# Right-hand side of a chunked delta-rule recurrence: two runs of products joined into one, with the state and the decayed keys copied into its operands

## The chip, the core and the metric

The kernel runs on one core of one Trainium2 chip. The metric is the device time of one execution in microseconds (us); lower is better. The five engines of the core run their own instruction streams and meet at semaphores: TensorE (PE in the profile, its weight loads PEld), VectorE (DVE), ScalarE (ACT), GpSimd (POOL) and SyncE (SP, which here only starts transfers).

## What is computed

One decoder layer for a prompt of 528 tokens (16 meta tokens and 512 more) and 8 sample tokens: a combined projection, a branch with the RWKV-7 recurrence, a branch with retention, gates, an output projection, and a mixture of 16 experts. The change touches only the recurrence. Cut to it, the reference reads:

```python
def step(S, inp):                       # per head, S is 64 x 64
    r_t, w_t, k_t, v_t, kk_t, a_t = inp
    sa = jnp.einsum('bhvk,bhk->bhv', S, -kk_t)
    S = (S * w_t[:, :, None, :]
         + sa[..., None] * (kk_t * a_t)[:, :, None, :]
         + v_t[..., None] * k_t[:, :, None, :])
    y = jnp.einsum('bhvk,bhk->bhv', S, r_t)
    return S, y
s_end, ys = lax.scan(step, s0, xs)
```

There are 8 heads of 64 channels. The kernel holds them as 4 pairs (index `p`), the two heads of a pair (index `s`) on partitions 0 to 63 and 64 to 127.

## The kernel before

The prompt's 528 positions are cut into 9 chunks: eight of 64 positions and a last one of 16. Inside a chunk the vectors `sa` of all positions solve a triangular system, and what a chunk hands on is the state `st`. Every chunk `c` runs through the same steps, named `wk_...` in a list that `order()` writes out by hand; each engine walks the same list and takes from it what is its own, in order:

- `wk_a`: TensorE makes the tables of key products; VectorE masks them into `ak[c % 2]` in two pieces, first the strictly lower one (under the step `wk_a`), later the other one (under the step `wk_m`).
- `wk_k`: TensorE transposes the values and the keys of the chunk; ScalarE copies the values into one half of the rows of `vals[c % 2]` (for head `s` the half `1 - s`) and the keys into `keys[c % 2]`.
- `wk_r`: TensorE makes the right-hand side in two runs of eight products. The first (line 1696 of the profile) multiplies the masked table by `vals`, over 128 rows; the other half of the rows of `vals` must be zero then. The second (line 1701) adds the decayed keys `ar` times the state `st`, over 64 rows. ScalarE copies the sum into `rr`.
- `wk_sa`, `wk_y`, `wk_sb`: the solve, half a chunk at a time. `wk_y` multiplies the lower left block of the masked table by the first half of the result. ScalarE writes the results into the zeroed half of the rows of `vals`.
- `wk_s`: TensorE makes the new state's products (line 1741) and the outputs (lines 1747 and 1752); VectorE then adds and scales the state in two operations and raises `s_st`.

GpSimd zeroes the half of `vals` of a chunk as soon as the outputs of the chunk two before are made (line 1346), and between these memsets starts the few small transfers of the sample tokens.

The steps of neighbouring chunks are laced into five bursts per chunk, and between two bursts stand pieces of other products (the gate and branch projections, lines 1418 and 1441), which are there to keep TensorE at work while the other engines pass results on. `take(1)` puts one such piece in; the list `between[i]` holds steps that are put in one by one behind the pieces after burst `i`. The pieces' results are read out of two psum banks by ScalarE or VectorE, and a piece of a new product can start only when its bank was read out (`s_free`).

In each burst the order on TensorE is fixed: burst 0 of a chunk holds one step of the triangular inverse (`wk_t`), one of its other half (`wk_x`), `wk_r` and then the transposes `wk_k` of the next chunk (lines 1652 and 1655); burst 3 ends with the tables `wk_a` of the next chunk (line 1623); burst 4 ends with `wk_s`. Three pieces stand behind each burst, two where the recurrence begins and behind the last bursts.

On ScalarE and VectorE nearly every operation is issued through a helper, so most of ScalarE's rows carry line 1921 and most of VectorE's lines 2171 and 2174. A product of fp32 operands stands as two matmul instructions in the profile: eight products are 16 rows.

## Time and profile before

| | |
|---|---|
| median of 3 runs | 784.97 us (782.35 to 786.86) |
| the profiled execution | 785.65 us, span of the profile 783.8 us |
| TensorE busy | 748.3 us, 95% |
| VectorE, ScalarE, GpSimd busy | 428.4, 209.4, 50.0 us |
| granted TensorE clock, mean | 0.984 of 2.4 GHz |

The span is the time from the first to the last instruction of the profiled execution. A row of a timeline gives the start in us from the beginning of the span, the length in us (of all instructions merged in the row), the engine, the source line, the operation, what it writes and reads, and in brackets how long the engine had been idle and what released it. The recurrence lies between 290 and 515 us.

### The profile page before, as it was taken

The numbers are of one execution on the slowest core, as the hardware profiler recorded it, in microseconds if no ns is written. First come the engines' busy times: TensorE is split into PE (matmuls) and PEld (weight loads), VectorE is DVE, ScalarE is ACT, GpSimd is POOL, SyncE is SP. The second block draws the span as 40 slices with busy tenths as digits, with TensorE's granted clock in tenths as the row PEclk, the third lists the DMA queues.
The fourth block names the chain that finished last, engine by engine and source line by source line (L and its number), as shares of the span: only waits on it lengthen the run. The fifth ranks groups of instructions, "written<-read, shape, count | busy, mean of one in ns | idle before, by whom it ended". The sixth has DMA issues, their size and how long they took to land.

```text
span 783.8 us, 20001 instructions
## 1 busy us (share of the span) xinstructions
PE 748.3 (95%) x8472; PEld 533.0 (68%) x8472; DVE 428.4 (55%) x862; ACT 209.4 (27%) x491; POOL 50.0 (6%) x70
## 2 busy tenths in 40 slices
PE   7999899999999989999999999999999689999995
PEld 5887677787778767778887878778888533333331
DVE  5966667788778674756555655355214432112146
ACT  4222222254524213212212233210031401111135
POOL 0000000000000000010000000000000011221221
PEclk9999999999999999999999999999999779999998
DMA  9552432532211101112441102083935689999956
GB/s 325 187 211 89 149 124 82 196 111 69 94 55 55 55 29 58 45 53 60 123 138 57 57 29 84 2 309 141 402 118 209 220 318 404 397 393 388 389 205 226
DMA packets 38135, 130.44 MB, mean 166 GB/s; under 512 B 6267, under 2 KB 16763, under 8 KB 33184
## 3 DMA queue, kind: packets, MB, share of 16 engines
q1 hardware_dynamic: 32544, 115.07, 39.4%
q0 software_dynamic: 5504, 14.10, 6.1%
q8 instruction: 68, 1.11, 0.6%
q14 instruction: 19, 0.16, 0.1%
HBM read 111.13 MB, written 18.66 MB: 166 GB/s over the span
## 4 chain that ended last, share of the span: by engine, by line
PE 87%; DVE 6%; DMA 3%; issue 2%; ACT 1%; SPq 0%; POOL 0%; POOLq 0%; DVEq 0%; ACTq 0%
PE psum L1460 21%; PE psum L1822 11%; PE psum L2771 11%; PE psum L1441 11%; PE psum L2805 5%; DVE arena L2171 4%; PE psum L1418 3%; PE psum L1393 2%; PE psum L1405 2%; PE psum L2751 1%; PE psum L1667 1%; PE psum L1681 1%; PE psum L1583 1%; PE psum L1623 1%; DMA u_rows<-arena 1%
## 5 line engine op out<-in xcount | busy, mean ns | idle before, releaser
L2171 DVE TENSOR_TENSOR arena<-arena 128x268 f32<-128x268 f32 (+13 forms) x322 | 176.4, 548 | 51.1 <-ACT arena L1921 28.7
L1460 PE MATMUL psum<-arena 128*128 128x268 f32 x784 | 188.3, 392 | 0.0
L1460 PEld LDWEIGHTS psum<-arena 128*128 128x128 f32 x784 | 145.3, 189 | 33.3 <-issue 6.7
L1921 ACT ACTIVATE arena<-psum 128x268 f32<-128x268 f32 (+7 forms) x207 | 83.2, 411 | 302.2 <-PE psum L1460 138.5
L1441 PE MATMUL psum<-arena 128*128 128x260 f32 x392 | 97.4, 393 | 0.9 <-DVE arena L2171 0.6
L2171 DVE TENSOR_TENSOR arena<-psum,arena 128x256 f32<-128x256 f32 (+7 forms) x151 | 60.4, 405 | 59.6 <-PE psum L1681 14.4
L1822 PE MATMUL psum<-arena 128*128 128x260 f32 x384 | 88.3, 384 | 1.5 <-DVE arena L2171 0.8
L2771 PE MATMUL psum<-arena 128*32 128x512 f32 (+1 forms) x640 | 86.8, 605 | 0.5 <-DVE arena L2936 0.3
L1441 PEld LDWEIGHTS psum<-arena 128*128 128x128 f32 x392 | 71.3, 190 | 16.4 <-issue 4.1
L1822 PEld LDWEIGHTS psum<-arena 128*128 128x128 f32 x384 | 71.1, 189 | 15.6 <-DVE arena L2174 2.1
L2936 DVE TENSOR_TENSOR arena<-psum,arena 128x256 f32<-128x256 f32 (+2 forms) x38 | 24.2, 662 | 103.2 <-ACT arena L2840 84.6
L1921 ACT ACTIVATE arena<-arena 128x260 f32<-128x260 f32 (+11 forms) x121 | 49.2, 452 | 89.9 <-PE psum L1834 57.7
L2771 PEld LDWEIGHTS psum<-arena 128*32 128x32 f32 (+1 forms) x640 | 25.5, 117 | 58.3 <-issue 57.7
L2174 DVE SCALAR_TENSOR_TENSOR arena<-arena 128x536 f32<-128x536 f32 (+9 forms) x77 | 48.8, 634 | 7.3 <-ACT arena L1921 3.2
L2805 PE MATMUL psum<-arena 128*32 128x512 f32 (+1 forms) x288 | 40.2, 595 | 0.0
L2174 DVE SCALAR_TENSOR_TENSOR arena<-psum,arena 128x260 f32<-128x260 f32 (+2 forms) x23 | 10.1, 441 | 45.7 <-PE psum L1822 40.2
L1418 PE MATMUL psum<-arena 128*128 128x260 f32 x128 | 31.5, 389 | 0.0
L2171 DVE TENSOR_TENSOR arena<-arena,psum 128x260 f32<-128x260 f32 (+4 forms) x35 | 17.6, 514 | 22.7 <-PE psum L1441 19.0
L2174 DVE SCALAR_TENSOR_TENSOR arena<-arena,psum 128x260 f32<-128x260 f32 x32 | 13.7, 427 | 24.8 <-PE psum L1418 15.1
L1346 POOL MEMSET arena<- 64x256 f32 (+1 forms) x18 | 5.6, 312 | 334.3 <-PE psum L1752 201.6
L1418 PEld LDWEIGHTS psum<-arena 128*128 128x128 f32 x128 | 23.2, 189 | 4.5 <-issue 0.4
L2840 ACT ACTIVATE arena<-psum 128x256 f32<-128x256 f32 x12 | 4.6, 386 | 79.5 <-PE psum L2771 79.5
(235 smaller groups left out, 692.9 us busy)
## 6 DMA issues: line engine op xcount, KB each, us to landing
arena<-in_w_gu SPq DMA_DIRECT2D x16, 2048.0 KB, 19.7
arena<-in_w_in SPq DMA_DIRECT2D x45, 512.0 KB, 4.4
arena<-in_w_dn SPq DMA_DIRECT2D x16, 1024.0 KB, 17.0
arena<-in_w_out SPq DMA_DIRECT2D x2, 2048.0 KB, 15.2
arena<-in_x SPq DMA_DIRECT2D x8, 268.0 KB, 5.5
arena<-arena SPq DMA_DIRECT2D x16, 134.0 KB, 4.5
arena<-in_x SPq DMA_DIRECT2D x1, 2144.0 KB, 15.6
arena<-arena SPq DMA_DIRECT2D x4, 520.0 KB, 6.6
```

Of the source, the lines that this page charges most:

```text
L1393: last = mm(ps, wt[:, i, k, :], xg[:, k, cols(hf)], start=(k == 0), stop=(k == KD - 1))
L1405: last = mm(ps, fill_in(0)[side][:, k // 2, k % 2, :], u[:, k, cols2(hf)], start=(k == 0), stop=(k == KD - 1))
L1418: last = mm(ps, bb_tile(m)[:, k, :], ret_o[:, k, cols2(hf)], start=(k == 0), stop=(k == NP - 1))
L1441: last = mm(ps, w[:, k // 2, k % 2, :], x[:, k, :], start=(k == 0 and i in (0, 1, 3)), stop=(k == KD // 2 - 1), skip_group_check=i not in ...
L1460: last = mm(ps, w[:, k, :], x[:, k, :], start=(k == 0 and i in (0, 1, 3)), stop=(k == KD // 2 - 1), skip_group_check=i not in (0, 1, 3))
L1822: last = mm(ps, w[:, k, :], x[:, k, cols2(hf)], start=(k == 0), stop=(k == nk - 1))
L1921: run(nc.scalar.activation(out, in_, fn, **kw), s)
L2171: run(v.tensor_tensor(out, a, b, op), s)
L2174: run(v.scalar_tensor_tensor(out, a, sc_, b, op0, op1), s)
L2771: last = mm(bank(2 + i % 2)[part], ue[:, i % 2, k, part], w_gu[x % NWE][:, k, :], start=(k == 0), stop=(k == KD - 1))
L2805: last = mm(bank(down_bank(e) + q)[part], hht(e)[:, f, part], w_dn[x % NWE][:, f, 512 * q:512 * q + 512], start=(f == 0), stop=(f == 1))
L2936: v.tensor_tensor(out, x, y, op).then_inc(s, 1)
```

## The change

The first run of `wk_r` multiplied zeros over half of its rows. These rows now carry the second run's operands: ScalarE copies the state into the half of `vals` that was zeroed (step `wk_v`), and the decayed keys into the matching rows of the masked table (step `wk_l`). What stood in those rows of the table is still needed by `wk_y`, so ScalarE first copies the block that `wk_y` reads into a tile of its own, `below` (step `wk_b`), which lies on a constant that is no longer used. The second run of `wk_r` and GpSimd's memsets of `vals` go; one memset of `keys` is added for the last, short chunk. TensorE waits in `wk_r` for the copies (`s_kq`) where it waited for the state, the mask and the memset.

```diff
@@ order() @@
-                   of(c + 1, ("wk_m",)) + prep(c + 3, ("wk_p", 0), ("wk_p", 1)),
-                   prep(c + 3, ("wk_p", 2), ("wk_p", 3)) + so[2:3]]
+                   of(c + 1, ("wk_b",), ("wk_m",), ("wk_l",)) + prep(c + 3, ("wk_p", 0), ("wk_p", 1)),
+                   of(c + 1, ("wk_v",)) + prep(c + 3, ("wk_p", 2), ("wk_p", 3)) + so[2:3]]
@@ tiles @@
+        below = at(NP * H, NP, H, start=CON["reset"][0])
@@ GpSimd @@
-                if c < 2:
-                    job_done(pool, ("j_w", len(PAIRS) - 1, SEVEN - 1))
-                else:
+                if CHUNKS[c][1] < C:
                     pool.wait_ge(s_ps, 2 * c - 2)
-                for s in range(2):
-                    x = half(s, C) if CHUNKS[c][1] == C else slice(0, P)
-                    nc.gpsimd.memset(vals[c % 2][x, :, s, :], 0.0).then_inc(s_zero, 1)
-                pool.wait_ge(s_zero, 2 * c + 2)
+                    nc.gpsimd.memset(keys[c % 2], 0.0).then_inc(s_zero, 1)
+                    pool.wait_ge(s_zero, 1)
@@ TensorE @@
                 elif kind == "wk_r":
                     c = step[1]
                     q = c % 2
-                    pe.wait_ge(s_st, c + 1)
                     pe.wait_ge(s_toks, 2 * c + 2)
-                    pe.wait_ge(s_tri, TRI[("wk_a", c)])
                     if c:
                         pe.wait_ge(s_y, c)
-                    pe.wait_ge(s_zero, 2 * c + 2)
+                    pe.wait_ge(s_kq, 2 * RH + 4 * (c + 1))
                     for p in range(NP):
                         for s in range(2):
                             _, w, _, part = wk(c, s)
-                            mm(psum[part, 3072 + 64 * p:3072 + 64 * p + 64], ak[q][:, p, s, 0, 0:w], vals[q][:, p, s, :],
-                               start=(p == 0), stop=False, skip_group_check=True)
-                    for p in range(NP):
-                        for s in range(2):
-                            _, w, full, part = wk(c, s)
-                            last = mm(psum[part, 3072 + 64 * p:3072 + 64 * p + 64], ar[c % 3][full, p, 0, 0:w], st[full, p, :],
-                                      start=False, stop=True, skip_group_check=True)
+                            last = mm(psum[part, 3072 + 64 * p:3072 + 64 * p + 64], ak[q][:, p, s, 0, 0:w], vals[q][:, p, s, :],
+                                      start=True, stop=True)
                     last.then_inc(s_psa, 1)
...
-                            last = mm(psum[64 * s + H:64 * s + 64, 1536 + 64 * p:1536 + 64 * p + 64], ak[c % 2][g, p, s, 0, H:C],
+                            last = mm(psum[64 * s + H:64 * s + 64, 1536 + 64 * p:1536 + 64 * p + 64], below[g, p, :],
@@ ScalarE @@
+                elif kind == "wk_b" and CHUNKS[step[1]][1] > H:
+                    c = step[1]
+                    act.wait_ge(s_tri, TRI[("wk_a", c)])
+                    if c:
+                        act.wait_ge(s_py, c)
+                    for s in range(2):
+                        f(below[half(s, H)], ak[c % 2][half(s, H), :, s, 0, H:C])
+                elif kind == "wk_l":
+                    c = step[1]
+                    w = CHUNKS[c][1]
+                    act.wait_ge(s_tri, TRI[("wk_a", c)])
+                    act.wait_ge(s_ab, c + 1)
+                    for s in range(2):
+                        f(ak[c % 2][half(s, C), :, s, 0, 0:w], ar[c % 3][half(s, C), :, 0, 0:w], s=s_kq)
+                elif kind == "wk_v":
+                    c = step[1]
+                    act.wait_ge(s_st, c + 1)
+                    if c >= 2:
+                        act.wait_ge(s_ps, 2 * c - 2)
+                    else:
+                        job_done(act, ("j_w", len(PAIRS) - 1, SEVEN - 1))
+                    for s in range(2):
+                        f(vals[c % 2][half(s, C), :, s, :], st[half(s, C)], s=s_kq)
```

How this stands in the engines' streams is shown at three places. On TensorE, burst 0 of chunk 4, from the inverse's step to the transposes of chunk 5. Before (1667 is the inverse, 1696 and 1701 the two runs of the right-hand side, 1652 and 1655 the transposes, 1441 a piece):

```order
L1667 MATMUL psum<-arena 32x32 [waits s_xl,s_tt]
L1667 MATMUL psum<-arena 32x32 x15
L1696 MATMUL psum<-arena 64x64 [waits s_y,s_tri,s_zero,s_toks,s_st]
L1696 MATMUL psum<-arena 64x64 x7
L1701 MATMUL psum<-arena 64x64 x8
L1652 MATMUL psum<-arena 64x128 [waits s_y1,s_tri,s_ab]
L1652 MATMUL psum<-arena 64x128 x3
L1655 MATMUL psum<-arena 128x128 x4
```

On TensorE at the same place, after the change (1664 was 1667, 1691 was 1696, 1649 and 1652 are the transposes):

```order
L1664 MATMUL psum<-arena 32x32 [waits s_xl,s_tt]
L1664 MATMUL psum<-arena 32x32 x15
L1691 MATMUL psum<-arena 64x64 [waits s_kq,s_y,s_toks]
L1691 MATMUL psum<-arena 64x64 x7
L1649 MATMUL psum<-arena 64x128 [waits s_y1,s_tri,s_ab]
L1649 MATMUL psum<-arena 64x128 x3
L1652 MATMUL psum<-arena 128x128 x4
```

The second run is gone, and the first one waits for ScalarE's copies instead of the state, the mask and the memset.

On ScalarE, from the end of burst 2 of chunk 3 to the right-hand side of chunk 4. Before (2084 writes the solve's results into `vals`, `s_ps` releases the outputs' copy, `s_psa` that of the right-hand side):

```order
L1921 ACTIVATE arena<-arena 128x4 [waits s_st,s_ab,s_act]
L1921 ACTIVATE arena<-arena 128x4x64
L1921 ACTIVATE arena<-arena 128x256
L2084 ACTIVATE arena<-psum 32x4x64 [waits s_psa]
L2084 ACTIVATE arena<-psum 32x4x64
L1921 ACTIVATE arena<-psum 128x4x64 [waits s_ps,s_act]
L1921 ACTIVATE arena<-psum 128x256 [waits s_psa]
```

On ScalarE at the same place, after the change (lines moved: 2097 was 2084, 1911 was 1921):

```order
L1911 ACTIVATE arena<-arena 128x4 [waits s_st,s_ab,s_act]
L1911 ACTIVATE arena<-arena 128x4x64
L1911 ACTIVATE arena<-arena 128x256
L2097 ACTIVATE arena<-psum 32x4x64 [waits s_psa]
L2097 ACTIVATE arena<-psum 32x4x64
L1911 ACTIVATE arena<-arena 32x128 [waits s_py,s_tri,s_act]
L1911 ACTIVATE arena<-arena 32x128 [waits s_act]
L1911 ACTIVATE arena<-arena 64x4x64 [waits s_ab,s_tri,s_act]
L1911 ACTIVATE arena<-arena 64x4x64
L1911 ACTIVATE arena<-psum 128x4x64 [waits s_ps]
L1911 ACTIVATE arena<-arena 64x4x64 [waits s_ps,s_st]
L1911 ACTIVATE arena<-arena 64x4x64
```

Two copies of 32x128 (`wk_b`) and two of 64x256 (`wk_l`) stand behind the mask's semaphore `s_tri`, and two more of 64x256 (`wk_v`) between the outputs' copy and the right-hand side's, behind the state's semaphore `s_st`.

On VectorE, the list in `between[3]` is longer by two, so that the steps in it come a piece later. Around the tables of chunk 3, before (128x8x64 are the two masks, `s_pab` releases the first; the last two rows prepare a later chunk):

```order
L2171 TENSOR_TENSOR arena<-psum,arena 128x8x64 [waits s_ps,s_pab,s_xl]
L2171 TENSOR_TENSOR arena<-psum,arena 128x8x64 [waits s_tri]
L2171 TENSOR_TENSOR arena<-arena 128x512 [waits s_tri]
L2171 TENSOR_TENSOR arena<-arena 64x4x64 [waits s_px,s_pab,s_e,s_sum0]
L2171 TENSOR_TENSOR arena<-arena 64x4x64 [waits s_dve]
```

On VectorE at the same place, after the change:

```order
L2184 TENSOR_TENSOR arena<-psum,arena 128x8x64 [waits s_ps,s_pab,s_xl]
L2184 TENSOR_TENSOR arena<-arena 128x512 [waits s_tri]
L2184 TENSOR_TENSOR arena<-psum,arena 128x8x64 [waits s_sum0]
L2184 TENSOR_TENSOR arena<-arena 64x4x64 [waits s_px,s_pab,s_e,s_tri]
L2184 TENSOR_TENSOR arena<-arena 64x4x64 [waits s_dve]
```

The second mask moved behind a sum of weights (128x512) that the pieces need; the first mask, which the new copies wait for, keeps its place.

## Rows read from the trace of the kernel before

**Rows 1.** The page: busy time of each engine, and the chain by engine.
```profile
PE 748.3 (95%) x8472; PEld 533.0 (68%) x8472; DVE 428.4 (55%) x862; ACT 209.4 (27%) x491; POOL 50.0 (6%) x70
...
PE 87%; DVE 6%; DMA 3%; issue 2%; ACT 1%; SPq 0%; POOL 0%; POOLq 0%; DVEq 0%; ACTq 0%
```

**Rows 2.** Windows: length, busy us of PE, PEld, DVE, ACT, POOL, clock, DMA share, GB/s.
```profile
290.00:515.00 225.00, 219.50 (x4837) 176.12 (x4838) 127.24 (x286) 58.97 (x152) 10.49 (x26) 0.99 0.22 66
515.00:783.80 268.80, 249.20 (x1685) 136.26 (x1683) 90.30 (x224) 56.16 (x102) 33.50 (x28) 0.96 0.78 297
```

**Rows 3.** Waits, 290 to 520 us: who waited for whom, us in total, times, longest.
```profile
POOL arena L1346 <- PE psum L1752: 201.6, 7, 60.4
...
ACT arena L1921 <- PE psum L1752: 37.9, 9, 6.8
ACT arena L1921 <- PE psum L1701: 32.3, 9, 4.8
```

**Rows 4.** Groups of PE by line, 290 to 515 us: busy us, mean ns, idle before.
```profile
L1701 PE MATMUL psum<-arena 64*64 64x64 f32 (+1 forms) x144 | 6.5, 228 | 1.6 <-issue 1.6
...
L1696 PE MATMUL psum<-arena 128*64 128x64 f32 (+1 forms) x144 | 6.1, 226 | 0.0
```

**Rows 5.** Timeline, end of chunk 3 to the transposes of chunk 5.
```profile
394.45 0.69 PE L1741 MATMUL psum<-arena 128*64 128x64 f32 x16
...
394.97 0.64 PE L1747 MATMUL psum<-arena 128*64 128x64 f32 x16
...
395.54 0.68 PE L1752 MATMUL psum<-arena 64*64 64x64 f32 x16
...
396.15 2.90 PE L1418 MATMUL psum<-arena 128*128 128x260 f32 x12
396.32 0.39 ACT L1921 ACTIVATE arena<-psum 128x256 f32<-128x256 f32 x1 [5.89 <-PE psum L1752]
...
396.79 0.43 DVE L2171 TENSOR_TENSOR arena<-arena 128x256 f32<-128x256 f32 x1
...
399.72 0.69 PE L1696 MATMUL psum<-arena 128*64 128x64 f32 x16
...
400.34 0.68 PE L1701 MATMUL psum<-arena 64*64 64x64 f32 x16
...
400.95 0.63 PE L1652 MATMUL psum<-arena 128*64 128x128 f32 x4
...
401.41 0.60 PE L1655 MATMUL psum<-arena 128*128 128x128 f32 x4
...
401.67 0.79 ACT L2063 ACTIVATE arena<-psum 64x256 f32<-64x256 f32 x2 [0.22 <-PE psum L1652]
...
401.85 0.82 PE L1441 MATMUL psum<-arena 128*128 128x260 f32 x3
```

**Rows 6.** Timeline, end of chunk 7 to the right-hand side of the last chunk.
```profile
501.42 2.02 PE L1441 MATMUL psum<-arena 128*128 128x260 f32 x8
...
502.06 0.43 DVE L2171 TENSOR_TENSOR arena<-arena 128x256 f32<-128x256 f32 x1
...
503.37 0.63 PE L1696 MATMUL psum<-arena 128*16 128x64 f32 x16
...
503.92 0.63 PE L1701 MATMUL psum<-arena 64*16 64x64 f32 x16
504.48 1.61 PEld L1441 LDWEIGHTS psum<-arena 128*128 128x128 f32 x8
```

**Rows 7.** Groups of ACT by shape, 290 to 515 us: busy us, mean ns, idle before.
```profile
L2084 ACT ACTIVATE arena<-psum 32x256 f32<-32x256 f32 x32 | 12.2, 380 | 37.6 <-PE psum L1730 22.9 <-PE psum L1711 14.3
...
L1921 ACT ACTIVATE arena<-psum 128x512 f32<-128x512 f32 x7 | 4.1, 581 | 0.1
```

**Rows 8.** Timeline, tables of chunk 3: mask, bank readings, the next pieces.
```profile
365.62 1.42 DVE L2171 TENSOR_TENSOR arena<-psum,arena 128x512 f32<-128x512 f32 x2 [1.09 <-PE psum L1623]
366.69 0.39 ACT L1921 ACTIVATE arena<-psum 128x260 f32<-128x260 f32 x1 [1.44 <-PE psum L1441]
366.97 0.41 ACT L1921 ACTIVATE arena<-arena 128x260 f32<-128x260 f32 x1
...
368.38 0.39 ACT L1921 ACTIVATE arena<-psum 128x260 f32<-128x260 f32 x1 [1.00 <-PE psum L1441]
...
370.96 0.49 PE L1441 MATMUL psum<-arena 128*128 128x260 f32 x1
```

**Rows 9.** Chain in time order, 290 to 346 us: pauses for which nothing shows.
```profile
292.10 1.58 issue
...
343.19 1.14 issue
```

More of the change, by code:

```diff
@@ L2056, in _ @@
                     if CHUNKS[c][1] < C:
[L2057 removed]
+                        act.wait_ge(s_zero, 1)
                     w = CHUNKS[c][1]
```

1 line of the change is left out of this document (removed).

## The prediction

> **What bounds the kernel now.** I read the page first: engine totals, then the chain that ended last. TensorE is busy for 748.3 of 783.8 us and holds 87% of the chain, VectorE 6%, transfers 3%, and no other engine more than 1% [rows 1]. An average over stages can mislead, so the second view is the windows. In the recurrence, 290 to 515 us, TensorE is busy for 219.5 of 225.0 us at a granted clock of 0.99, its 2.4 GHz level, VectorE for 127.2 and ScalarE for 59.0 [rows 2]. The reader should see two things: a microsecond of TensorE work taken out here is a microsecond of the chain, unless a wait takes its place, and ScalarE is idle for about 166 us, so it has room for more work if that work comes in time. The third view, the waits, says whom the passive engines wait for: GpSimd's memsets wait 201.6 us for TensorE's line 1752, ScalarE 37.9 us for the same line and 32.3 us for line 1701, the run that the change removes [rows 3]. They wait for TensorE, not the other way round.
>
> After 515 us the transfers carry 297 GB/s with a DMA share of 0.78 [rows 2]. I asked whether they would keep the end where it is. They would not: in the code the loads of that stage are started behind the recurrence's last state (`s_st`) and behind later products, so they begin as much earlier as TensorE gets there, and the chain stays TensorE's.
>
> **The second run of the right-hand side.** It is 144 matmul rows, nine chunks of 16 [rows 4]. What a run costs is not the length of its rows, since they overlap, but the time from its start to the next line's start: line 1701 starts at 400.34 and the transposes at 400.95, 0.61 us [rows 5]. The same step reads 0.61 or 0.62 in chunks 1 to 7; in the short last chunk it is 503.92 to 504.48, 0.56 us [rows 6]. In chunk 0 a pause falls into the run [rows 9]; without the pause I count it as 0.61. So 8 x 0.61 + 0.56 = 5.44 us go. Nothing else on TensorE stands beside it, so all of it lies on the chain.
>
> **What the first run becomes.** Its products keep their shape: 128 rows were streamed before too, half of them zeros. Each product now opens and closes its own sum; the state's products at line 1741 do so already and are no slower: 394.45 to 394.97, 0.52 us, against 0.62 for line 1696 (399.72 to 400.34) [rows 5]. One unknown is here. Line 1741 is followed by a line of its own tile form, 128*64; line 1696 is followed by another form, 64*64, and lasts 0.10 us longer. So a change of form seems to cost about 0.10 us, and the run that goes takes two changes with it and puts one back, or none if the transposes count as the same form. Bounds: 0, or 8 x 0.10 = 0.8 us more gain (the last chunk has no transposes behind it). I take 0: the transposes' two lines are 128*64 and 128*128 by the record, yet from the first to the second it is 0.46 us (400.95 to 401.41) and from the second to the piece 0.44 (401.41 to 401.85) [rows 5], so no change shows between them, and the first behaves like the wide form.
>
> The Trainium skill, page "TensorEngine Tiling (Array Packing)", section "Tiling Modes", says that changing the tiling mode drains TensorE while a change of tile inside a mode does not. By that, and with transposes in the right-hand side's mode, the sum would be the larger one; the 0.10 us in rows 5 agrees with the drain, and no row here shows the transposes behind that run.
>
> The same page's section "Overview" gives a contraction of 64 rows or less up to twice the speed, which speaks against this change: the run that goes would be the cheap one. The rows do not bear it out, 0.61 us for the 64-row run against 0.62 for the 128-row run [rows 5].
>
> **The state's copies, and the wait they add.** Before, TensorE waited in `wk_r` for the state; now it waits for two copies that start when the state is ready. In chunk 3 the state's products and the outputs end at 396.15, and VectorE's second operation ends at 396.79 + 0.43 = 397.22, which is 1.07 us later. A pair of copies of 64x256 takes 0.79 us [rows 5]; the source is SBUF instead of psum, for which the nearest rows are 0.38 us each for 32x256 and 0.58 for 128x512 [rows 7], so a pair lies between 0.76 and 1.16. ScalarE may first read out one piece (0.39 us, ready about 1 us after the outputs). The copies then end 1.9 to 2.6 us after the outputs. TensorE reaches `wk_r` at 399.72, 3.57 us after them [rows 5]: the cover is three pieces and two steps of the inverse, and 1.0 to 1.7 us of it is left. The other chunks have 3.4 us or more, but for the last: only two pieces stand there. Its state is ready at 502.06 + 0.43 = 502.49 and TensorE arrives at 503.37 [rows 6]; the copies end at 502.53 + 0.79 = 503.32 by the pair's row, or 503.69 by the far bound. The wait added is 0 to 0.35 us, once; I take 0.1. Behind the waiting TensorE stand only the pieces and the solve of the last chunk.
>
> **The tables' copies.** `wk_b` and `wk_l` make ScalarE wait for VectorE's first mask. For `wk_b` no row has its shape; 32x256 at 0.38 [rows 7] bounds each from above, so two cost at most 0.76 and `wk_l` 0.79. What is queued behind them are bank readings for the pieces, and those release TensorE. Around chunk 3's tables the mask starts at 365.62 and ends about 0.7 later, and ScalarE reads banks at 366.69 and 368.38 [rows 8]. With the copies in between (the first reading, `wk_b` to 367.84, the operation of 0.41 that was at 366.97 to 368.25, `wk_l` to 369.04), the second reading starts at 369.0 instead of 368.4 and ends at 369.4. TensorE opens the next piece at 370.96 [rows 8]. The delay of 0.6 us has 1.5 us of cover, and I cost it at nothing. Around the tables of chunk 4 ScalarE does not read a bank at all: it had been idle for 5.89 us when the outputs came [rows 5]. If the cover were gone, the piece would start late by the whole overrun.
>
> **VectorE and GpSimd.** VectorE gets the same instructions in another order: the second mask and a later chunk's first preparations come one piece later. Their readers stand in the next burst or later, and the first mask and the state keep their places. Bounds: a gain of 0.1 us per chunk, where a sum of weights comes earlier, to a loss of 0.2, from VectorE's 127 of 225 us busy [rows 2]; I take 0. GpSimd loses memsets that nobody waited for long (its own wait was 201.6 us [rows 3]), and the sample tokens' transfers behind them go out earlier; at nothing.
>
> **The sum.** 785.65 - 5.44 + 0.1 = 780.3 us for the profiled execution, which lies 0.68 us above the median of the runs. Against that median, 784.97 - 5.34 = 779.6 us.
>
> **What moves for no reason of the change.** In the chain two pauses of 1.58 and 1.14 us stand in TensorE's stream with nothing that the profile shows [rows 9]. Thirty-two of TensorE's instructions per chunk go, so such pauses may fall elsewhere, vanish or double: 1.6 us either way.
>
> **Rivals.** *More than that.* The form change goes too (0.8 us) and the 1.58 us pause in chunk 0, which sits in the very run that goes, goes with it: 779.6 - 0.8 - 1.6 = 777.2. For it: the pause's place [rows 9]. Against it: if the pause comes from outside the run, it stays and meets the next line. *The time is given back.* The pauses come again for the same sum (1.58 + 1.14 = 2.7), and the readings behind the tables' copies overrun their cover by 0.2 us in eight chunks (1.6): 779.6 + 4.3 = 783.9. It needs the copies to be a third dearer than their rows, and VectorE late with the mask. *Slower.* ScalarE stands in line: the copies wait for the mask and then the state, and each wait holds back a bank reading that TensorE needs. From the numbers above this decides where ScalarE is held more than 1.5 us longer than I count. If VectorE comes to the mask behind two or three of its long operations and ScalarE is held 3.3 us, TensorE loses 1.8 us in each of eight chunks, 14.4 in all: 779.6 + 14.4 = 794.0. Against it: in chunk 3 the mask started 1.09 us after VectorE had gone idle, waiting for TensorE [rows 8]. *The cheap run.* If the 64-row run cost half, by the page's rule as a mechanism of this array, 2.7 us would go: 782.3, no measurable change; the starts of the lines contradict it.
>
> **How the numbers follow.** A measurement of this kernel can tell about 0.5%, or 3.9 us. Chances: my forecast 0.52 (777.8 to 781.0), more than that 0.22, given back 0.14, the cheap run 0.03, slower 0.09. Faster by over 0.5% (below 781.0): 0.52 + 0.22 = 0.74; within: 0.14 + 0.03 = 0.17; slower: 0.09. The range leaves out the slower case and the outer half of the given-back one: down to 779.6 - 0.8 - 1.6 = 777.2, less 0.4 for the copies' gains in VectorE's order, 776.8; up to 779.6 + 1.6 for the pauses, + 0.25 for the last chunk's far bound, + 1.6 for overrun readings, 783.0.
>
> **What would show it.** Lines 1696 and 1701 should be one line of 144 rows; from its start to the transposes' start 0.5 to 0.65 us; from the outputs' end to that start still about 3.5 us in chunks 1 to 7. The waits should show no row of TensorE waiting for ScalarE beyond 0.4 us. ScalarE's busy time should rise by about 18 x 0.79 + 16 x 0.35, some 20 us less overlaps, to at most 230. It is wrong if TensorE's busy time falls by 5 us and the span does not: then the waits name the engine that took it.

## The result, and the profile after

The changed kernel takes 773.31 us (median of 4 runs, 772.76 to 774.01) against 784.54 us for the kernel before (4 runs, 782.35 to 786.86) in the same comparison: a ratio of 0.985 with a 95% interval of 0.982 to 0.988. The prediction was 779.6 us, 776.8 to 783.0. The direction is right, the size is wrong: 11.2 us came where 5.3 were forecast, and the time lies below the range.

The page of the changed kernel, to be held against [rows 1] (busy us, share of the span; the chain by engine; the queue that brings instructions, packets and MB):

```profile
span 771.9 us, 19753 instructions
PE 740.1 (96%) x8328; PEld 527.0 (68%) x8328; DVE 428.4 (56%) x862; ACT 229.5 (30%) x543; POOL 45.3 (6%) x53
...
q8 instruction: 67, 1.10, 0.6%
...
PE 86%; DVE 5%; DMA 4%; issue 2%; ACT 1%; POOL 0%; SPq 0%; POOLq 0%; DVEq 0%; ACTq 0%
```

TensorE is still the bound. Its 144 matmul rows of the second run are gone (8472 to 8328), but its busy time fell by 8.2 us, more than that run's 5.4; the span fell by 11.9. ScalarE went up by the 20 us that were worked out. So the question is where the other 6 us come from.

The waits of TensorE (who waited for whom: us in total, times, longest):

```profile
PE psum L2764 <- DMA arena<-u_rows,ids: 4.2, 1, 4.2
...
PE psum L1652 <- issue: 1.1, 1, 1.1
...
PE psum L1675 <- issue: 0.5, 1, 0.5
```

In the recurrence TensorE waits for ScalarE once, 0.4 us in line 1812, and the kernel before has the same wait in line 1822; none is new, as forecast. In place of pauses of 1.58 and 1.14 us [rows 9], and of two shorter ones of 0.58 and 0.40 us, there is one of 1.08 and one of 0.47.

The steps of the change themselves, first in a whole chunk. Timeline from chunk 3's outputs to the transposes behind the right-hand side (start, length, engine, line; in brackets the idle time before), against [rows 5]:

```profile
387.79 0.64 PE L1737 MATMUL psum<-arena 128*64 128x64 f32 x16
388.35 0.68 PE L1742 MATMUL psum<-arena 64*64 64x64 f32 x16
388.96 2.90 PE L1415 MATMUL psum<-arena 128*128 128x260 f32 x12
...
389.61 0.43 DVE L2184 TENSOR_TENSOR arena<-arena 128x256 f32<-128x256 f32 x1
390.07 0.86 ACT L1911 ACTIVATE arena<-arena 64x256 f32<-64x256 f32 x2 [0.60 <-DVE arena L2184]
...
392.48 0.69 PE L1691 MATMUL psum<-arena 128*64 128x64 f32 x16
393.09 0.63 PE L1649 MATMUL psum<-arena 128*64 128x128 f32 x4
```

The one run starts at 392.48 and the transposes at 393.09: 0.61 us, where two runs took 1.23. The state's two copies (390.07 to 390.93) end 1.55 us before TensorE arrives, 3.52 us after the outputs. In the last, short chunk the cover is thinner, as the prediction said ([rows 6] are the same steps before):

```profile
491.39 0.43 DVE L2184 TENSOR_TENSOR arena<-arena 128x256 f32<-128x256 f32 x1
491.85 0.86 ACT L1911 ACTIVATE arena<-arena 64x256 f32<-64x256 f32 x2 [0.60 <-DVE arena L2184]
...
492.86 0.63 PE L1691 MATMUL psum<-arena 128*16 128x64 f32 x16
493.42 1.80 PE L1438 MATMUL psum<-arena 128*128 128x260 f32 x7
```

The copies end at 492.71 and TensorE starts at 492.86. From the start of the state's products to this start it is 3.81 us here (489.05 to 492.86) against 3.65 before (499.72 to 503.37): a wait of 0.16 us, once.

The tables' copies, against [rows 8], with everything 6.55 us earlier at this place:

```profile
360.13 0.39 ACT L1911 ACTIVATE arena<-psum 128x260 f32<-128x260 f32 x1 [1.44 <-PE psum L1438]
360.41 1.84 ACT L1911 ACTIVATE arena<-arena 32x128 f32<-32x128 f32 x5
...
362.28 0.39 ACT L1911 ACTIVATE arena<-psum 128x260 f32<-128x260 f32 x1
...
364.40 0.93 PE L1438 MATMUL psum<-arena 128*128 128x260 f32 x3
```

The five merged operations hold ScalarE from 360.41 on; the second bank reading starts at 362.28 where 368.38 - 6.55 = 361.83 would be undisturbed. It is 0.45 us late, and the piece that it releases is not late at all (370.96 - 6.55 = 364.41).

The rest of the difference lies elsewhere. Laying the two traces side by side, start by start, the changed kernel is ahead by 1.49 us when the first right-hand side starts (289.56 against 291.05, before anything that the change touches on TensorE), by 10.51 when the last one starts (492.86 against 503.37), by 11.07 behind the recurrence, and by 12.08 behind the wait for `u_rows` in the experts' stage. Of the 1.49 us, 0.9 arise in the first products: twelve matmuls of one line take 5.50 us before and 4.46 after. The trace's record of the granted clock, at its 2.4 GHz level, begins at 10.5 us in the one and at 8.4 us in the other; ahead of it a matmul of that line takes 0.45 us, behind it 0.22. Inside the recurrence the gain grows by 0.61 at each right-hand side, and jumps at a few other places.

### The profile page after: what moved, and what is told of

The parts are those of the page before. It is cut to its first block, busy times and chain, and to the rows that moved or that the text cites. A ratio compares the mean times of both kernels' runs of the same rounds, so it can differ in the third digit from the quotient of the medians.

```text
span 771.9 us, 19753 instructions
## 1 busy us (share of the span) xinstructions
PE 740.1 (96%) x8328; PEld 527.0 (68%) x8328; DVE 428.4 (56%) x862; ACT 229.5 (30%) x543; POOL 45.3 (6%) x53
## 4 chain that ended last, share of the span: by engine, by line
PE 86%; DVE 5%; DMA 4%; issue 2%; ACT 1%; POOL 0%; SPq 0%; POOLq 0%; DVEq 0%; ACTq 0%
PE psum L1457 23%; PE psum L1812 11%; PE psum L1438 11%; PE psum L2784 9%; PE psum L2818 4%; PE psum L1415 4%; DVE arena L2184 3%; PE psum L1402 2%; PE psum L1390 2%; PE psum L1664 1%; PE psum L2764 1%; PE psum L1678 1%; PE psum L1580 1%; PE psum L1675 1%; DMA u_rows<-arena 1%
## 5 line engine op out<-in xcount | busy, mean ns | idle before, releaser
L1911 ACT ACTIVATE arena<-arena 64x256 f32<-64x256 f32 (+11 forms) x173 | 69.0, 430 | 104.1 <-PE psum L1824 57.7
L2784 PEld LDWEIGHTS psum<-arena 128*32 128x32 f32 (+1 forms) x640 | 25.4, 117 | 58.2 <-issue 57.6
L2818 PEld LDWEIGHTS psum<-arena 128*32 128x32 f32 (+1 forms) x288 | 10.8, 115 | 21.3 <-issue 21.3
```

The source lines that it names most:

```text
L1911: run(nc.scalar.activation(out, in_, fn, **kw), s)
L2784: last = mm(bank(2 + i % 2)[part], ue[:, i % 2, k, part], w_gu[x % NWE][:, k, :], start=(k == 0), stop=(k == KD - 1))
L2818: last = mm(bank(down_bank(e) + q)[part], hht(e)[:, f, part], w_dn[x % NWE][:, f, 512 * q:512 * q + 512], start=(f == 0), stop=(f == 1))
```

## What the jumps are: pauses at the edges of instruction packets

The largest jump is in chunk 0. Timeline of TensorE in the kernel before:

```profile
291.66 0.44 PE L1701 MATMUL psum<-arena 64*64 64x64 f32 x7
293.68 0.66 PE L1701 MATMUL psum<-arena 64*64 64x64 f32 x9 [1.58 <-issue]
294.27 1.06 PE L1652 MATMUL psum<-arena 128*64 128x128 f32 x4
...
299.30 0.45 PE L1678 MATMUL psum<-arena 32*32 32x32 f32 x32
```

and in the changed kernel:

```profile
289.56 0.69 PE L1691 MATMUL psum<-arena 128*64 128x64 f32 x16
290.18 0.63 PE L1649 MATMUL psum<-arena 128*64 128x128 f32 x4
290.65 0.49 PE L1652 MATMUL psum<-arena 128*128 128x128 f32 x3
292.22 0.27 PE L1652 MATMUL psum<-arena 128*128 128x128 f32 x1 [1.08 <-issue]
```

The pause stood inside the run that goes, yet it did not go. It stands behind the same number of matmuls from the start of the right-hand side in both kernels: 16 + 7 = 23 before, 16 + 4 + 3 = 23 after. So it belongs to a place in the instruction stream, not to an operation. Counting matmuls from one pause to the next shows which place. Windows of TensorE from pause to pause (us, busy, and in brackets the matmuls), first of before, then of after:

```profile
293.60:311.90 18.30, 17.75 (x377) 0.91 0.21 61
311.95:344.25 32.30, 30.91 (x754) 1.00 0.14 44
344.30:416.12 71.82, 70.88 (x1762) 1.00 0.35 102
```

```profile
292.15:331.25 39.10, 38.41 (x880) 1.00 0.21 63
```

377, 754, 1762 and 880 are 3, 6, 14 and 7 times 125.7 to 125.9. The page has the same number in another form: the instruction queue brought 67 packets in 1.10 MB, 16 KB each, for 8328 matmuls and as many weight loads, so some 125 matmuls to a packet. The Trainium skill, page "Advanced Engine Details and Errata", section "ISA Cache", gives 16 KB or 256 instructions as the line size of that cache. The trace agrees: 126 matmuls with a weight load each are 252, and with the waits TensorE has 17488 rows before and 17191 after, for 68 and 67 packets, 257 to a packet.

In the transfers' view a packet comes just ahead of each of these pauses. The kernel before, 290.9 to 292.4 us (GB/s in 40 slices, then the queue):

```profile
GB/s 0 0 0 437 0 0 0 0 0 0 0 0 0 0 0 0 0 0 0 0 0 0 0 0 0 0 0 0 0 0 0 0 0 0 0 0 0 0 0 0
...
q8 instruction: 1, 0.02, 5.4%
```

It is the only transfer in that stretch: it starts at 291.04 and ends at 292.33. TensorE stops at 292.10 and goes on at 293.68, 1.35 us behind the landing. At the other three pauses of this trace the packet had landed 0.2 to 0.9 us before TensorE stopped, and it went on 1.3 to 1.5 us behind the landing. The bursts of small products use a packet up fastest: the 87 matmuls in the last 1.8 us before this pause are two thirds of one (first row of the windows below). Whether the bursts outrun the supply, or the packets come late, can be read from all the traces together, further below; no run here slowed a burst down to test it.

A pause can cost more than its length. Windows of the kernel before (length, busy us of PE, PEld, DVE, ACT, POOL, then the granted clock):

```profile
290.30:292.10 1.80, 1.77 (x87) 1.53 (x88) 1.72 (x3) 0.00 (x0) 0.00 (x0) 1.00 0.04 9
292.10:293.68 1.58, 0.00 (x1) 0.00 (x0) 1.48 (x4) 0.00 (x0) 0.00 (x0) 1.00 0.00 0
293.68:297.10 3.42, 3.42 (x20) 2.98 (x20) 1.49 (x7) 2.03 (x5) 0.00 (x0) 0.51 0.02 7
297.20:299.30 2.10, 2.10 (x11) 1.51 (x9) 0.69 (x1) 0.39 (x1) 0.00 (x0) 1.00 0.00 0
```

Behind the pause TensorE's granted clock is at half, 1.2 GHz, for 3.4 us. From the transposes' start to line 1678 that makes 5.03 us (294.27 to 299.30); the same stretch without it takes 3.63 us in a later profile of the changed kernel (290.71 to 294.34), so 1.4 us more; and the nine matmuls left of the run took 0.59 us (293.68 to 294.27), where nine of sixteen at 0.61 are 0.34. Together the half clock cost 1.65 us.

So the profiled pair parts like this: 5.44 us for nine runs, less 0.16 for the last chunk's wait; 3.70 us of pauses in the recurrence before (1.58, 0.58, 1.14, 0.40) against 1.55 after, 2.15; 1.65 for the clock; 1.49 before the first right-hand side; 1.0 at the wait for `u_rows`. That is 11.6 of 11.9. What of this the change makes, and what would be otherwise in the next execution or with the packets' edges elsewhere, no pair of profiles can tell.

## Experiments

Theory A, supply: the run that goes is worth its own 5.4 us, and the rest is TensorE's supply of instructions, pauses at packets' edges that fell elsewhere. Theory B: other parts of the change (copies, VectorE's order, GpSimd's missing memsets) carry the rest.

**Idle instructions that were none.** The first three kernels were to shift the packets' edges by idle instructions:

```
             mm = nc.tensor.matmul
+            for _ in range(64):          # 128, 192
+                pe.nop(nofuse=True)
```

> The kernel before with 64 idle instructions put at the head of TensorE's stream, where TensorE waits some 5 us for its first transfer; nothing else is changed. Two theories of the 6 us beyond the forecast. Theory A, supply: TensorE's instructions come in packets of 16 KB (the instruction queue of the profile), and the pauses marked issue (1.58, 0.58, 1.14, 0.40 us in the recurrence) stand where a packet was used up before the next had come; the change took 1.2 packets of instructions out and moved the places. By A 64 instructions move them too: the pause at 292.10 is gone or stands at another instruction, and the time differs from the kernel before by 1 us or more in at least one of the three padded kernels (779 to 787). Theory B, the change's own parts: the pauses have nothing to do with the instructions' places; by B the time is 784.5 within 0.7 and the pauses stay at the same lines.

> The kernel before with 128 idle instructions at the head of TensorE's stream, half a packet of 16 KB. Theory A (supply): pauses at other instructions than before and than with 64, time 779 to 787, and within the three padded kernels a spread of 2 us or more. Theory B (the change's own parts): 784.5 within 0.7, pauses at the same lines as before.

> The kernel before with 192 idle instructions at the head of TensorE's stream, three quarters of a packet. Theory A (supply): pauses elsewhere again, 779 to 787; if the idle instructions take longer than the 5 us that TensorE waits at the start, its first product comes later than 5.3 us, and that is taken off. Theory B: 784.5 within 0.7, pauses at the same lines.

Measured: 781.68 us (779.58 to 785.48), 783.69 (781.53 to 787.37) and 783.35 (780.03 to 787.08), against 781.6 for 25 runs of before (778.53 to 785.48). As a shift they tell nothing: the idle instructions do not reach the program. All three profiles have 20001 instructions, as before, and 68 packets, and their pauses have not moved in the stream. They are repeats of the kernel before, and as such worth a good deal. In these 55 runs the same program spreads over 9 us, 778.5 to 787.4 (over 12, up to 790.6, with the runs of the later sets). Its pauses in the recurrence add up to 3.70, 0.23, 4.73 and 2.09 us in four profiles, and they come at the same few matmuls (the 2039th, 2416th, 3170th, 4932nd and a few more), sometimes there and sometimes not. The three runs with which the prediction began, 784.97 in the middle, were a high sample: the medians of 25, 19, 19 and 7 runs are 781.6, 784.1, 782.5 and 782.3.

**The run alone.** The kernel before with the second run cut out; each product of the first run then opens and closes its own sum, as in the changed kernel, and nothing else is done:

```
-                    for p in range(NP):
-                        for s in range(2):
-                            _, w, full, part = wk(c, s)
-                            last = mm(psum[part, ...], ar[c % 3][full, p, 0, 0:w], st[full, p, :],
-                                      start=False, stop=True, skip_group_check=True)
```

> The kernel before without the second run of the right-hand side (the state's term is left out of the right-hand side, so that its output isn't the reference's); no copies on ScalarE, VectorE's order and GpSimd's memsets as before. Theory A (supply): most of the whole gain is here, since the run's 288 instructions go from TensorE's stream: 773 to 777 (784.5 - 5.4, less 2 to 6 for pauses). Theory B (the other parts of the change carry the rest): 784.5 - 5.4 = 779.1 within 0.8, with the pauses of before still there.

Measured: 773.06 us (771.46 to 774.53), ratio 0.988 (0.985 to 0.992) to before. The 8.5 us are in A's range and against B's 5.4: what goes beyond the run's own time comes without any copy, reorder or memset. Its profile has no pause in the recurrence at all.

**The changed kernel again, and with its run put back as dead work.** The second run is made ahead of the one run and written over:

```
                     pe.wait_ge(s_kq, 2 * RH + 4 * (c + 1))
+                    for p in range(NP):
+                        for s in range(2):
+                            _, w, full, part = wk(c, s)
+                            mm(psum[part, ...], ar[c % 3][full, p, 0, 0:w], st[full, p, :],
+                               start=True, stop=True)
```

> The changed kernel itself once more, beside more runs of the kernel before on the same chip, since 55 runs of the kernel before's program (its own and the three whose idle instructions never reached the program) spread from 778.5 to 787.4. Theory A (supply): the gain is the 5.4 us of the run and 1.5 to 4 us of pauses, so 7 to 9.5 us against the median of many runs of before, less than the 11.2 of the first four. Theory B (other parts of the change carry the rest): the gain is 10 us or more, larger than the 8.5 us that the kernel without the second run showed.

> The changed kernel with the second run put back as work that nobody reads: its 8 products per chunk are made ahead of the one run and written over by it; ScalarE's copies, VectorE's order and GpSimd's missing memsets stay. Theory A (the run's own time and its instructions are all of the gain): the time is that of the kernel before within 2 us, ratio 0.997 to 1.003, and pauses marked issue come back. Theory B (other parts carry 3 to 6 us): it stays 3 us or more faster than before.

Measured: the changed kernel 772.46 us (771.89 to 773.14), ratio 0.985 (0.979 to 0.991); with the dead run 784.61 us (778.65 to 789.79), ratio 0.999 (0.996 to 1.003) to before. The expectation of A on the first number was too low: it is 11.6 us, not 7 to 9.5. The second decides against B: with the copies, the order and the missing memsets in place and the run put back, nothing of the gain is left, within some 3 us by the interval. The dead run's timeline in chunk 0 shows both parts of what it costs, its own 0.61 us (290.14 to 290.75) and the pause at the 2040th matmul:

```profile
290.14 0.68 PE L1691 MATMUL psum<-arena 64*64 64x64 f32 x16
290.75 0.45 PE L1696 MATMUL psum<-arena 128*64 128x64 f32 x8
292.96 0.70 PE L1696 MATMUL psum<-arena 128*64 128x64 f32 x8 [1.76 <-issue]
```

Its other pauses are again whole packets apart, 9, 10, 4 and 6 of them:

```profile
292.90:342.90 50.00, 48.57 (x1131) 0.97 0.17 51
342.95:393.90 50.95, 50.71 (x1260) 1.00 0.34 101
393.92:415.90 21.98, 20.70 (x504) 1.00 0.33 101
415.95:447.10 31.15, 30.04 (x755) 1.00 0.17 48
```

**Shifting the edges with real instructions.** Small products on a constant, where TensorE waits some 5 us for its first input; 16, 32 or 48 of them are 64, 128 or 192 instructions, a quarter, a half and three quarters of a packet:

```
             pe.wait_ge(s_set, 1)
+            for _ in range(32):          # 16, 48
+                mm(psum[0:32, 3072:3104], ones[:, 0:32], ones[:, 0:32], start=True, stop=True)
```

> The kernel before with 32 small products (128 instructions, half a packet of 16 KB) put at the head of TensorE's stream, where it waits some 5 us for its first input; nothing else differs. Theory A (pauses stand at the packets' edges): the pauses of before behind the 7th product of line 1701 in chunk 0, in line 1623 and at line 1741 are gone from these instructions, and where there are pauses they stand 64 products earlier or later in the stream than those of before (or whole packets, some 126 products, from there); the time can come out anywhere between 777 and 787. Theory B (they belong to these lines): the pauses stay at lines 1701, 1623 and 1741 (each a line or two further down here).

> The changed kernel with the same 32 small products (128 instructions) at the head of TensorE's stream. Theory A: the two pauses of the changed kernel (1.08 us in line 1652 of chunk 0, 0.47 us in line 1675) leave these instructions; the time moves by up to 3 us from the changed kernel's, either way. Theory B: the pauses stay, and the time is the changed kernel's within 0.7 us.

> The changed kernel with 16 small products (64 instructions, a quarter of a packet) at the head of TensorE's stream. 32 such products made it 3.7 us slower (776.15 against 772.46, same chip). Theory A (the place of the packets' edges): this one lies somewhere else, 772 to 778, not tied to the number of products; every pause of the recurrence stands a whole number of packets (126 products) from the 2039th product of the stream. Theory C (the small products themselves cost, by what they do at the start): half of 3.7, 774.3 within 0.7, and 778 for 48 products.

> The changed kernel with 48 small products (192 instructions, three quarters of a packet) at the head. Theory A: 772 to 778, not in line with the number of products. Theory C: 772.5 + 1.5 x 3.7 = 778 within 0.7.

> The kernel before with 16 small products (64 instructions) at the head. Theory A: 778 to 787, pauses at packets' edges. Over the four places of the edges (0, 64, 128, 192 instructions) the means of the two kernels give what the change is worth apart from the luck of the place: by A 7 to 9.5 us (5.4 of the run, the rest fewer pauses); if pauses are luck alone, 5.4 within 1. Theory C: 0.85 us over the kernel before for every 8 products.

> The kernel before with 48 small products (192 instructions) at the head. Theory A: 778 to 787, pauses at packets' edges, at other products of the code than with none, 64 or 128 instructions. Theory C: 5.5 us slower than the kernel before.

Measured, medians in us; the first column is the kernel without such products (of before the mean of its medians of 25, 19, 19 and 7 runs; of after the mean of 773.31, 772.46 and the 772.35 of a third set below):

| edges shifted by | 0 | 64 | 128 | 192 instructions | mean |
|---|---|---|---|---|---|
| before | 782.6 | 782.3 | 782.4 | 783.4 | 782.7 |
| after | 772.7 | 775.4 | 776.2 | 773.6 | 774.5 |
| gain | 9.9 | 7.0 | 6.2 | 9.7 | 8.2 |

Half a packet of instructions that do nothing makes the changed kernel 3.7 us slower (776.15 against 772.46 on the same chip, ranges apart). Theory C, that the products themselves cost it, falls: with 48 of them it had 778 for the changed kernel and 5.5 us more for before, and 773.64 and 783.35 were measured. The products do change the start: in these four kernels with 32 or 48 of them the record of the granted clock, at 2.4 GHz, begins at 4.2 to 6.3 us, in those with 16 or none at 8.4 us or later. That is the same for both kernels, and an earlier full clock would make them faster, not slower. And the pauses left their instructions: with 128, the changed kernel has none in chunk 0 and one where none was, 34.0 packets behind the 2039th matmul of the stream (the products in front counted):

```profile
473.03 0.21 PE L1666 MATMUL psum<-arena 16*16 16x16 f32 x4
474.16 0.32 PE L1666 MATMUL psum<-arena 16*16 16x16 f32 x12 [0.92 <-issue]
```

In before the shift moves pauses as well (its profile with 128 has one, 35.0 packets behind), but the medians agree within 1 us; there the scatter of one program is larger than what the place does. A's number for the mean was 7 to 9.5 us; measured are 8.2.

**A second removal.** Is the excess over 5.4 us what any removal of instructions brings? The outputs have a second run of the same size, line 1742. It was taken out of the changed kernel in the same manner:

```
+                elif kind == "wk_o":
...
+                    act.wait_ge(s_tri, TRI[("wk_m", c)])
+                    for s in range(2):
+                        f(ak[c % 2][half(s, C), :, s, 1, 0:w], ar[c % 3][half(s, C), :, 1, 0:w], s=s_kq)
...
-                            last = mm(psum[full, ...], st[full, p, :], ar[c % 3][full, p, 1, 0:w],
-                                      start=False, stop=True, skip_group_check=True)
```

> The changed kernel a third time, for the comparison with the next three on the same chip: 772 to 774 by either theory.

> The changed kernel with the same step done once more, on the outputs: the second run of the outputs (line 1742, 8 products per chunk, 0.61 us from its start to the next line) goes, and ScalarE copies the decayed receptances into the masked table as well (two more copies of 64x256 per chunk); what is computed stays the same. Theory A (a removed run is worth its own 9 x 0.61 = 5.4 us, and the rest of the first gain was the place of the packets' edges): 772.5 - 5.4 = 767 at an average place, within 3 us for the place this one happens to have. Theory D (fewer instructions in TensorE's stream always give back 3 us more of pauses, wherever the edges are): 772.5 - 8.5 = 764.

> The same kernel with one run for the outputs too, and 16 small products (64 instructions) at the head of TensorE's stream. Theory A: the mean of the places 0, 64 and 128 lies 5.4 us below the changed kernel's mean over the same three places (774.7 from 772.5, 775.4 and 776.2), at 769.3 within 1; this one between 766 and 772. Theory D: the mean at 766 or lower.

> The same kernel with one run for the outputs too, and 32 small products (128 instructions) at the head. Theory A: 766 to 773, the mean of the three places at 769.3 within 1; all pauses of the recurrence a whole number of packets (126 products) from the 2039th product. Theory D: 761 to 767, mean at 766 or lower.

One sentence of these expectations is wrong: what is computed does not stay the same. By the time of the outputs the solve's results have replaced the state in those rows of the values, so this kernel leaves the state's term out of the outputs and spoils the solve's; it says what the run costs, and is no version to use.

Measured: 772.35 us for the changed kernel (771.37 to 773.29), 769.68, 774.9 and 768.81 us for the three without the outputs' run, edges shifted by 0, 64 and 128. Against the changed kernel at the same three places (772.35, 775.36, 776.15) the gains are 2.7, 0.5 and 7.3 us, 3.5 on average (only the first pair was measured on one chip). D's 8.5 us do not come; A's 5.4 within 1 is missed too, by 2 us. The profiles show where it goes. The step itself is worth what it was worth before, line 1737 to the next line in the kernel without the run (compare 0.56 + 0.61 us from 387.79 to 388.96 above):

```profile
386.75 0.64 PE L1737 MATMUL psum<-arena 128*64 128x64 f32 x16
387.32 2.90 PE L1415 MATMUL psum<-arena 128*128 128x260 f32 x12
```

Laid beside the changed kernel's third profile, start by start, it gains some 0.61 us at each of eight chunks and 0.57 in the last, 5.45 in all; and it loses 1.40 us to three pauses where the other has none, and 0.6 to one longer wait for VectorE. The one with 64 instructions in front has seven pauses, 6.35 us, and 3.4 us at half clock behind one of them.

**All profiles together.** Pauses longer than 0.15 us with nothing else to show, 285 to 520 us: how many, and their sum; the wait of the experts' first product for `u_rows`; start of the first and of the last right-hand side.

| kernel | span | pauses | sum | u_rows | first | last |
|---|---|---|---|---|---|---|
| before | 783.8 | 4 | 3.70 | 5.26 | 291.05 | 503.37 |
| b_pad64 (= before) | 777.7 | 1 | 0.23 | 4.85 | 291.43 | 498.01 |
| b_pad128 (= before) | 781.8 | 5 | 4.73 | 5.17 | 291.23 | 502.07 |
| b_pad192 (= before) | 781.0 | 4 | 2.09 | 4.95 | 291.49 | 500.51 |
| b_head64 | 779.8 | 2 | 1.62 | 5.18 | 290.33 | 499.32 |
| b_head128 | 778.3 | 1 | 0.90 | 5.41 | 289.85 | 497.21 |
| b_head192 | 780.4 | 5 | 2.91 | 5.30 | 291.02 | 500.07 |
| a_deadrun | 784.2 | 5 | 5.08 | 4.93 | 290.14 | 504.28 |
| after | 771.9 | 2 | 1.55 | 4.24 | 289.56 | 492.86 |
| after_again | 770.3 | 1 | 0.34 | 3.59 | 290.53 | 492.17 |
| after_third | 769.5 | 0 | 0 | 3.71 | 290.10 | 491.23 |
| a_head64 | 774.0 | 3 | 2.54 | 4.14 | 291.03 | 495.20 |
| a_head128 | 773.6 | 1 | 0.92 | 4.87 | 290.65 | 493.21 |
| a_head192 | 770.0 | 2 | 1.07 | 4.79 | 289.13 | 491.05 |
| b_norun2 | 769.5 | 0 | 0 | 3.76 | 290.25 | 491.58 |

All 36 pauses of this table, and the 11 of the kernels without the outputs' run, stand a whole number of packets (125.7 matmuls, within 0.05 of a packet) from the 2039th matmul. The eight profiles with the second run have a mean span of 780.9 us, the seven without it 771.3. Of these 9.6 us, 5.44 are the runs; 1.7 are pauses (2.66 against 0.92 on average); some 0.4 the half clock, which two of the eight have (some 1.65 us each) and none of the seven; 1.0 the wait for `u_rows` (5.13 against 4.16); and 0.6 the start of the first right-hand side, where the two groups overlap and nothing was changed.

That the pauses wait for the packets shows when each edge is held against its own packet. Counted with the waits, all 47 pauses stand behind 193 to 195 rows of a block of 256, and between 285 and 520 us TensorE passes 704 such edges in the 18 profiles. At the 47 with a pause it goes on 1.25 to 1.59 us behind the landing of the packet; at the other 657 it gets there 1.20 us or more behind it, 3.2 in the middle. The packet is behind for one of two reasons. At ten pauses TensorE had used up the 256 rows ahead of the edge in 2.1 to 3.3 us, where 5.3 is the middle of the edges without a pause: there the bursts outran the supply. So it is at the 2416th matmul, where before and its three repeats all pause (3.1 us each time). At the other 37 those rows had lasted 4.0 to 6.1 us, and the packet's own transfer had started late, 2.0 to 4.7 us behind the edge before, against 1.0 in the middle of the edges without a pause. The 2039th matmul is the plain case: in b_pad64 and b_pad192, which have no pause there, the transfer starts 1.2 and 1.0 us behind the edge before, in before and b_pad128, which have one, 4.3 and 3.0 us. The transfers from that edge on, 4 us each, first of before (286.7 to 290.7 us, no instruction packet), then of b_pad64 (287.2 to 291.2 us):

```profile
GB/s 20 20 0 0 0 0 0 0 0 0 0 0 0 0 0 0 0 0 0 0 0 0 0 0 0 0 0 0 0 0 0 0 0 0 0 0 0 0 0 0
```

```profile
GB/s 10 0 0 0 0 0 0 0 0 0 0 164 0 0 0 0 0 0 0 0 0 0 0 0 0 0 0 0 0 0 0 0 0 0 0 0 0 0 0 0
...
q8 instruction: 1, 0.02, 1.5%
```

What holds a packet's transfer back in one execution and not in the next, no run here shows.

## Why the prediction was wrong

Point by point, in the order of the prediction:

- **The second run, 5.44 us.** Right. In the side by side of the traces the gain grows by 0.61 us at each right-hand side, in a_deadrun the loss is 0.61 again, and the outputs' run shows the same number once more.
- **What the first run becomes, 0 for the change of form.** Right. From the one run to the transposes it is 0.61 us (392.48 to 393.09), not 0.1 less. By the record the run and the first transposes even have the same form, 128*64, so the change of form was not what made a line before the transposes 0.10 us longer. The rule of the Trainium skill that was weighed there ("TensorEngine Tiling (Array Packing)", section "Tiling Modes") would have given 0.8 us that did not come.
- **The state's copies.** Right: a pair takes 0.86 us (bounds 0.76 to 1.16), ends 1.5 us before TensorE arrives, and the last chunk waits 0.16 us (0 to 0.35, taken 0.1).
- **The tables' copies.** Right: the second reading comes 0.45 us late (0.6 forecast), the piece behind it 0.
- **VectorE, GpSimd.** Right, as far as the runs can tell: with the run put back the time is that of before, ratio 0.996 to 1.003, which is some 3 us either way.
- **What moves for no reason of the change, 1.6 us either way.** This is the step that failed. It was sized from the two longest pauses of one chain [rows 9]. The recurrence of that profile held four, and half clock behind one, 5.3 us in all (3.70 + 1.65); the same program had between 0.23 and 4.73 us of pauses in its other profiles; where they can fall is set by the count of instructions ahead of them, which the change alters by more than a packet, and whether one falls there changes with the execution. The changed kernel's profile held 1.55 us of pauses and no half clock behind one, so 3.8 us of the profiled pair's 11.9 are this term. It should have read 0 to 5 us of gain, since the kernel before paid it and a good place pays nothing. The sum also had no term for what lies outside the recurrence, 1.49 us ahead of it and 1.0 at the wait for `u_rows` in the profiled pair.
- **The base.** 784.97 us was the median of three runs of a program that spreads over 12 us and whose larger samples have a median of 782.6. About 2.3 us of the miss are there: against 782.6 the forecast of a 5.3 us gain would have been 777.3 us, inside the range but still 4.6 above the 772.7 that came. The range's low end takes 0.4 us for VectorE's order where the bound given for it, 0.1 in each of eight chunks, makes 0.8; 776.4 would not have held the result either.
- **The rivals.** "More than that" had the right sign and named the pause in chunk 0, for the wrong reason: the pause does not go with its run, it stays at the 23rd matmul and in other executions is not there at all. "Given back" and "slower" did not come, and the cheap run is refuted by 0.61 us a chunk.

What stays open is, first, why a packet starts late. Then, of the mean gain of 8.2 us, some 2.8 lie outside the run's own time. Fewer pauses are shown for a part of it, but not that they follow from the smaller number of instructions rather than from the four places tried; the second removal, with its 3.5 us, speaks against a rule that every removal pays more than its own time. And the shorter wait for `u_rows` is only described. Its place is this (VectorE's indices, GpSimd's gather), first before, then after:

```profile
622.07 0.17 DVE L1091 TENSOR_SCALAR ids<-arena 128x12 int32<-128x12 f32 x1
...
625.18 1.08 POOL L1127 DMA_INDIRECT arena<-u_rows,ids  x1 [143.70 <-issue]
```

```profile
611.01 0.17 DVE L1092 TENSOR_SCALAR ids<-arena 128x12 int32<-128x12 f32 x1
...
613.12 1.07 POOL L1128 DMA_INDIRECT arena<-u_rows,ids  x1 [141.74 <-issue]
```

The gather starts 2.94 us behind the indices before and 1.94 after. In the trace the last rows of `u_rows` that it waits for land at 623.74 before and 612.04 after, 1.50 and 0.86 us behind the indices' end, while the experts' weights are being loaded. TensorE's wait is short (3.6 to 4.2 us) without the run and with edges shifted by 0 or 64 instructions, long (4.8 to 5.4) with 128 or 192 and in every kernel with the run. So it isn't the run as such that makes it long; what does wasn't tried.

## What to carry to other kernels

A run of small products on the bounding engine is worth the time from its start to the next line's start, times its count, and that can be read to 0.01 us; copies that take its place on an idle engine cost nothing while they end before the bounding engine arrives. Before a forecast of 1% is set against a median, look at how far the program's own executions lie apart: three runs of a program that spreads over 12 us are a base of plus or minus 2 to 3 us. Pauses that the profile puts down to nothing belong into the sum with their full length, all of them, and the half clock behind them; if they stand whole packets of instructions apart, any change of the instruction count ahead of them moves them, and a kernel's gain should then be averaged over a few shifts.

## What the runs showed of the hardware

- In dense stretches TensorE can run out of instructions. They come in packets of 16 KB, some 126 fp32 matmuls with their weight loads; all 47 unexplained pauses of the recurrence, 0.15 to 1.76 us each, stood at a packet's edge and ended 1.25 to 1.59 us behind a packet's landing.
- Ten of these pauses came behind 256 rows used up in 2.1 to 3.3 us; at the other 37 the packet's transfer had started 2.0 to 4.7 us behind the edge before, where 1.0 us was the middle of the edges without a pause.
- Whether a packet comes in time changes from one execution to the next: the edge at the 2039th matmul cost 1.58, 0, 1.72 and 0 us in four profiles of one program.
- Behind three of the pauses over 1.1 us (1.58, 1.76 and 1.19 us) the granted clock fell to 1.2 GHz for 3.4 us; behind others as long (1.72 and 1.75 us) it did not.
- Instructions that do nothing useful, put where TensorE is idle, made the changed kernel up to 3.7 us slower (776.15 against 772.46 on one chip); with 192 of them the 0.9 us (773.6 against 772.7) lie within its scatter. Its pauses had moved with the packets' edges.
